# Asking head 0 for the first tile alone, and for its other tiles last

## The diff under test

Once the first tile's normalised tokens are turned, TensorE computes head 0's query and scores for these 128 tokens alone (`ask_first`, `match_first`), and VectorE makes only unit 0's indices before the units begin. Heads are then asked for all four tiles in the order 1, 2, ..., 7, 0: heads 1 and 2 at and in unit 0, the next five in units 1 to 5, and head 0, for the scores of tiles 1 to 3, in unit 6. Head 0's weights are loaded twice. The loads of the query weights, the stores of the scores and the waits follow that order. The turns of the late tiles move from unit 6's start to its middle, and the first late jobs from places 28 to 45 to places 30 to 46 (four places make a unit). Unit 0 now holds the retrieval of both unit 1 and unit 2.

```diff
@@ order of the late work
-TURN_PLACE = 6 * PLACES
+TURN_PLACE = 6 * PLACES + 2
-    places = [unit * PLACES + p for unit in range(7, 11) for p in (0, 1, 2)]
-    places += [11 * PLACES, 11 * PLACES + 1]
+    places = [30, 31, 32, 33, 34, 36, 37, 38, 40, 41, 42, 44, 45, 46]
@@ order of the heads
-        def route_head(i):
-            if 0 <= i < PH - LEAD:
-                return i + LEAD
+        def ordered(o):
+            if o < PH:
+                return (o + 1) % PH
+            return o
+        def order_of(head):
+            if head < PH:
+                return (head - 1) % PH
+            return head
+        def route(i):
+            if 1 <= i < PH - 1:
+                return i + 1
@@ sync
+            def load_wq(use):
+                b = use % WQ_BUFFERS
+                if use < WQ_BUFFERS:
+                    sp.wait_ge(product_done, FINAL * N_ALL + N_BRANCH)
+                elif use == WQ_BUFFERS:
+                    sp.wait_ge(first_query_done, 2)
...
+                head = 0 if use == 0 else ordered(use - 1)
+                sp.dma_start(wq[:, b], w_query[:, head % PH]).then_inc(wq_in[b], 16)
...
-                sp.wait_ge(scores_stored, 16 * (head + 1))
+                sp.wait_ge(scores_stored, 16 * (order_of(head) + 1))
...
-                if g == 22:
+                if g == 26:
                     sp.wait_ge(query_done, 2 * PH)
                     for c in range(STAGES):
                         load_chunk(c)
...
+                    if i == 0:
+                        load_wq(3)
+                        store_scores(0)
+                        load_wq(4)
+                        store_scores(1)
+                    o = route(i)
+                    if o is not None:
+                        store_scores(o)
+                        if o + 3 <= PH or PH + WQ_BUFFERS < o + 3 <= 2 * PH:
+                            load_wq(o + 3)
@@ tensor
-            for t in range(GT):
-                turn_h2(t)
-            for head in range(LEAD):
-                ask(2 * head)
-                ask(2 * head + 1)
-                match_keys(head)
+            def ask_first():
+                pe.wait_ge(h2T_ready, 1)
+                pe.wait_ge(wq_in[0], 16)
+                for c in range(2):
+                    for k in range(KO):
+                        last = pe.matmul(query[:, c, 0:P], wq[:, 0, k, c * P:(c + 1) * P], h2T[:, k, 0:P],
+                                         start=(k == 0), stop=(k == KO - 1))
+                    last.then_inc(first_query_done, 1)
+            def match_first():
+                pe.wait_ge(keys_in, 16)
+                pe.wait_ge(dve_taken, x2_taken(0, 0))
+                for c in range(2):
+                    pe.wait_ge(first_query_taken, c + 1)
+                    last = pe.matmul(first_match[:, c * NKEYS:(c + 1) * NKEYS], qhT[:, c, 0:P],
+                                     keys[:, c * NKEYS:(c + 1) * NKEYS], start=True, stop=True)
+                last.then_inc(first_match_done, 1)
+            turn_h2(0)
+            ask_first()
+            turn_h2(1)
+            match_first()
+            turn_h2(2)
+            turn_h2(3)
...
             for i in range(UNITS):
                 t, h = divmod(i, PH)
+                if i == 0:
+                    ask(0)
+                    ask(1)
                 if h == 0:
+                    if t == 0:
+                        pe.wait_ge(first_scores_ready, 1)
                     begin(t)
                 for p in range(PLACES):
                     late(i * PLACES + p)
+                    if i == 0 and p == 1:
+                        match_keys(0)
+                        ask(2)
+                        ask(3)
+                    if i == 0 and p == 2:
+                        match_keys(1)
+                    if route(i) is not None and p == 0:
+                        ask(2 * route(i))
+                        ask(2 * route(i) + 1)
+                    if route(i) is not None and p == 1:
+                        match_keys(route(i))
                     add_rows(i, range(2 * p * BATCH, 2 * (p + 1) * BATCH))
@@ scalar: before the units
+                take_h2T(0)
+                norm_x2(g, 2)
+                for c in range(2):
+                    act.wait_ge(first_query_done, c + 1)
+                    act.activation(qhT[:, c, 0:P], query[:, c, 0:P], ACT.Copy).then_inc(first_query_taken, 1)
+                take_h2T(1)
+                act.wait_ge(first_match_done, 1)
+                act.activation(mem.scores[:, 0], first_match.rearrange("p (c n) -> p c n", c=2), ACT.Copy).then_inc(
+                    first_scores_ready, 1)
+                norm_x2(g, 3)
+                take_h2T(2)
+                take_h2T(3)
+                numerators(0)
@@ scalar: in the units
+                    if i == 0 and b == 0:
+                        take_query(0)
+                    if i == 0 and b == 1:
+                        take_query(1)
+                    if i == 0 and b == 2:
+                        take_match(0)
+                    if i == 0 and b == 3:
+                        take_query(2)
+                    if i == 0 and b == 4:
+                        numerators(1)
+                        take_query(3)
+                    if i == 0 and b == 5:
+                        take_match(1)
@@ vector
-                for head in range(LEAD):
-                    best_of_sets(head)
-                    best_of_sums(head)
-                    indices(head)
-                    normalise(head)
+                best_of_sets(0)
+                best_of_sums(0)
+                indices(0)
+                normalise(0)
...
-                    if i + LEAD < UNITS:
+                    if i == 0:
+                        if b == 3:
+                            best_of_sets(1)
+                        if b == 4:
+                            best_of_sums(1)
+                        if b == 5:
+                            indices(1)
+                            normalise(1)
+                        if b == 6:
+                            best_of_sets(2)
+                        if b == 7:
+                            best_of_sums(2)
+                            indices(2)
+                    elif i + LEAD < UNITS:
                         if b == 5:
                             best_of_sets(i + LEAD)
```

More of the change, by code:

```diff
@@ L381, in build @@
         FINAL = EARLY - 1
+        first_match = bank[:, (N_OUT + GT) % BANKS, 0:2 * NKEYS]
         late_bank = [mem.banks[:, BANKS + n, :] for n in range(BANKS)]
@@ L471, in build @@
         out_stored = sem("out_stored")
+        first_query_done = sem("first_query_done")
+        first_query_taken = sem("first_query_taken")
+        first_match_done = sem("first_match_done")
+        first_scores_ready = sem("first_scores_ready")
         mixw_in = sem("mixw_in")
@@ L567, in stage_free, with store_scores @@
                 sp.wait_ge(split_ready, g * CHUNKS + (n + 1))
-            def load_wq(n):
-                b = n % WQ_BUFFERS
-                if n < WQ_BUFFERS:
+            def load_wq(use):
+                b = use % WQ_BUFFERS
+                if use < WQ_BUFFERS:
                     sp.wait_ge(product_done, FINAL * N_ALL + N_BRANCH)
-                elif PH <= n < PH + WQ_BUFFERS:
+                elif use == WQ_BUFFERS:
+                    sp.wait_ge(first_query_done, 2)
+                elif PH < use <= PH + WQ_BUFFERS:
                     sp.wait_ge(late_done, L_ALL)
                 else:
[L577 to L583, removed]
+                    sp.wait_ge(query_done, 2 * (use - WQ_BUFFERS))
+                head = 0 if use == 0 else ordered(use - 1)
+                sp.dma_start(wq[:, b], w_query[:, head % PH]).then_inc(wq_in[b], 16)
+            def store_scores(o):
+                sp.wait_ge(match_taken, o + 1)
+                sp.dma_start(scores_out[ordered(o), 1:].rearrange("t p c -> p t c"), key_scores[:, 1:, :]).then_inc(scores_stored, 16)
             def load_scores(i):
@@ L636, in group @@
                 sp.dma_start(hcur[:, 0, :], h2_out[0]).then_inc(hcur_in[0], 16)
-                store_scores(0)
-                load_wq(3)
-                store_scores(1)
             def load_x(t):
@@ L739, in late @@
                 if g == JOB_PLACES[L_ALL - 1] + 1:
-                    load_wq(PH)
                     load_wq(PH + 1)
+                    load_wq(PH + 2)
                 for t in range(GT):
@@ L857, in ask @@
             def ask(q):
-                head, c = divmod(q, 2)
-                pe.wait_ge(h2T_ready, (head // PH + 1) * GT)
-                pe.wait_ge(wq_in[head % WQ_BUFFERS], 16 * (head // WQ_BUFFERS + 1))
+                o, c = divmod(q, 2)
+                use = o + 1
+                pe.wait_ge(h2T_ready, (o // PH + 1) * GT)
+                pe.wait_ge(wq_in[use % WQ_BUFFERS], 16 * (use // WQ_BUFFERS + 1))
                 if q >= 2:
@@ L864, in ask @@
                 for k in range(KO):
```

(24 more changed lines are left out.)

## The computation

```python
def peer_ffn(x, w_q, keys_1, keys_2, u_tab, v_tab):
    q = (x @ w_q).reshape(B, S, PEER_HEADS, PEER_KEY_DIM)          # 8 heads, 256
    s1 = jnp.einsum('bshd,nd->bshn', q[..., :PEER_HALF], keys_1)   # 128 keys each
    s2 = jnp.einsum('bshd,nd->bshn', q[..., PEER_HALF:], keys_2)
    v1, i1 = lax.top_k(s1, PEER_TOPK)                              # 16 best of each set
    v2, i2 = lax.top_k(s2, PEER_TOPK)
    cand_s = (v1[..., :, None] + v2[..., None, :]).reshape(...)
    cand_i = (i1[..., :, None] * PEER_NKEYS + i2[..., None, :]).reshape(...)
    top_s, pos = lax.top_k(cand_s, PEER_TOPK)                      # 16 best sums
    idx = jnp.take_along_axis(cand_i, pos, axis=-1)
    gate = jax.nn.softmax(top_s, axis=-1)
    ...
    act = jax.nn.gelu(jnp.einsum('thkd,td->thk', u_tab[ib], xb)) * gb
    return jnp.einsum('thk,thkd->td', act, v_tab[ib])              # per block of 128 tokens
```

## Where the time went without the edit

| | us |
|---|---|
| median of 3 runs | 3201.84 (3201.29 to 3204.54) |
| profiled execution | 3196.8 |
| its span | 3195.0 |
| TensorE busy | 2825.6 (88%) |
| VectorE busy | 2289.3 (72%) |
| ScalarE busy | 587.4 (18%) |
| GpSimd busy | 1326.1 (42%) |
| DMA, mean over the span | 375 GB/s, 1197.97 MB |

### Profiler output for the unedited kernel

One profiled execution on the slowest core, in us unless ns is written; L12 is line 12 of the kernel. 1 busy time (PEld: TensorE's weight loads), 2 busy tenths in 40 slices (PEclk: granted clock), 3 DMA queues, 4 the chain that ended last, 5 costly groups with the idle time before them and its releaser, 6 DMA issues.

```text
span 3195.0 us, 24496 instructions
## 1 busy us (share of the span) xinstructions
PE 2825.6 (88%) x7566; PEld 1354.2 (42%) x7566; DVE 2289.3 (72%) x5635; ACT 587.4 (18%) x1125; POOL 1326.1 (42%) x1074
## 2 busy tenths in 40 slices
PE   8999899989999999899898999987777777777777
PEld 6777444434444444344343444433223232233222
DVE  1455476677688888887776777777777777777775
ACT  3321211131132233111112111111111111111110
POOL 3324143343344444433443434444444444444442
PEclk9999899999999999999999999999999999999999
DMA  4214599999999999999999999999999999999995
GB/s 148 80 61 145 217 421 421 394 419 411 399 386 419 420 412 418 419 414 396 418 381 422 404 422 421 421 421 420 421 420 421 421 421 420 421 421 421 421 419 242
DMA packets 196116, 1197.97 MB, mean 375 GB/s; under 512 B 20872, under 2 KB 36496, under 8 KB 62736
## 3 DMA queue, kind: packets, MB, share of 16 engines
q0 software_dynamic: 147456, 1073.81, 81.2%
q1 hardware_dynamic: 48528, 122.59, 10.3%
HBM read 1172.19 MB, written 24.13 MB: 374 GB/s over the span
## 4 chain that ended last, share of the span: by engine, by line
PE 51%; DMA 33%; DVE 11%; issue 3%; ACT 1%; POOL 0%; SPq 0%; DVEq 0%; ACTq 0%; POOLq 0%
DMA row<-in_experts,index 32%; PE banks L1195 27%; PE banks L865 6%; PE banks L1097 5%; DVE row L1799 3%; PE banks L922 2%; PE banks L923 2%; PE banks L924 2%; PE banks L1109 2%; PE banks L1119 2%; DVE diag L1680 1%; PE banks L1092 1%; DMA late_gates<-late_gates 1%; PE banks L878 1%; DVE ind L1512 1%
## 5 line engine op out<-in xcount | busy, mean ns | idle before, releaser
L1195 PE MATMUL banks<-row,diag 128*128 128x512 f32 x4096 | 1896.0, 616 | 334.2 <-DVE diag L1680 334.0
L816 POOL DMA_INDIRECT row<-in_experts,index x1024 | 1213.8, 1185 | 1612.0 <-PE banks L1195 1487.2
L1799 DVE CUSTOM_DVE_ANT_0 row<-row,hcur 128x1024 f32<-128x1024 f32 x1024 | 1234.1, 1224 | 569.6 <-DMA row<-in_experts,index 543.0
L1195 PEld LDWEIGHTS banks<-row,diag 128*128 128x128 f32 x4096 | 780.8, 196 | 1409.0 <-issue 870.0
L1420 ACT ACTIVATE gelu<-dots 128x2 f32<-128x2 f32 x512 | 104.2, 204 | 2127.5 <-DVE dots L1799 2127.4
L1680 DVE TENSOR_SCALAR diag<-params,gelu,gate 128x128 f32<-128x128 f32 x1024 | 307.4, 344 | 2.0 <-ACT gelu L1420 1.8
L865 PE MATMUL banks<-h2T,wq 128*128 128x512 f32 x512 | 224.1, 596 | 1.1 <-ACT h2T L1256 1.1
L797 POOL TENSOR_TENSOR w_low<-stage,w_high 128x1024 fp32r<-128x1024 f32 x46 | 112.1, 2437 | 210.5 <-ACT w_high L1249 210.5
L1097 PE MATMUL banks<-late_hT,late_stage 128*128 128x512 f32 x400 | 175.9, 593 | 0.3 <-ACT late_hT L1395 0.3
L865 PEld LDWEIGHTS banks<-h2T,wq 128*128 128x128 f32 x512 | 97.9, 192 | 123.9 <-issue 122.4
L1420 ACT ACT_TABLE_LOAD x101 | 129.6, 1283 | 1.8
(11 more groups left out here) (233 smaller groups left out, 1902.0 us busy)
## 6 DMA issues: line engine op xcount, KB each, us to landing
stage<-in_weights SPq DMA_DIRECT2D x38, 512.0 KB, 3.5
late_stage<-in_weights SPq DMA_DIRECT2D x38, 512.0 KB, 7.8
wq<-in_w_query SPq DMA_DIRECT2D x16, 1024.0 KB, 16.7
row<-in_experts,index POOLq DMA_INDIRECT x1024, 23.1
key_scores<-scores_out SPq DMA_DIRECT2D x16, 384.0 KB, 12.3
scores<-key_scores SPq DMA_DIRECT2D x48, 128.0 KB, 7.1
stage<-in_w_out SPq DMA_DIRECT2D x8, 512.0 KB, 3.7
xt<-merged_branches SPq DMA_DIRECT2D x8, 512.0 KB, 13.5
```

What stands on the lines that cost most here:

```text
L816: pool.indirect_dma_start(out=rows[s], out_offset=None, in_=experts_in, in_offset=bass.IndirectOffsetOnAxis(ap=mem.index[:, i % INDEXES, k ...
L1195: last = pe.matmul(y[i // PH % 2][:, c, :], mem.diag[:, n % DIAGS, :], rows[SLOT_OF[n]][:, D + c * GROUP:D + (c + 1) * GROUP], start=False ...
L1799: last = dve.tensor_tensor_reduce(out=u, in0=u, in1=hcur[:, t % 2, :], scale=1.0, scalar=0.0, op0=ALU.mult, op1=ALU.add, accum_out=mem.dot ...
```

## A guess before measuring

The prediction took the DMA stream of expert rows to bound the kernel behind the mixer. An 18 us earlier first gather, less 4, 2 and 4 us, gave 8 us faster: 3194 us, range 3185 to 3203 us.

## Timing with the edit

Run time stayed within half a per cent, up by 0.31%.

The changed kernel takes 3210.51 us (median, 3206.86 to 3213.46) against 3200.3 us for the kernel before (3197.14 to 3204.54) beside it: ratio 1.0031, 95% interval 1.0024 to 1.0038. It is slower by 10 us, where 8 us faster was forecast. The two profiled executions lie further apart than the medians: spans of 3211.7 and 3195.0 us, 16.7 us. So a difference read between these two traces overstates the typical one by some us.

A forecast was written before the change was run, and what follows sets the result against it.

The forecast's parts named there:

- The stall: Unit 6: VectorE waits nearly 20 us for head 0's stored and reloaded tile 1 scores; rows in flight cover most: minus 4 us.
- The premise that the end moves with the first gather: Expert stage: DMA engines are full from soon after the first gather, so the end moves with it; 18 us gained.
- The first gather: Ahead of the units: asking 128 tokens of head 0 first brings the first gather to 353.5 us, 18 us earlier.
- Unit 0: Unit 0: two asks stand between the rows' products, so ring slots come free late: minus 2 us.
- The eighth ask in unit 6: Unit 6: an ask for head 0's other tiles is added; about 44 us with an ask, 40 without: minus 4 us.
- the sum: Whole kernel: 18 - 4 - 2 - 4 = 8 us faster, 3194 us.
- The other side: Units 0 and 6: the ring drains, some 12 us each, about 3210 us; slower by over 0.2% given 0.13.

The follow-up runs named there:

- run 11: Not a follow-up run: the words belong to the sentence that the ring lets the gathers run 11 rows ahead of TensorE.

## Review

### Why the prediction was wrong

Below, a unit is 16 expert rows of one tile and head, the ring is the 11 slots that the gathers fill, an "ask" is the 13.7 us of TensorE matmuls for one head's queries of four tiles, and a "lead" is how much earlier the first dot product of a unit starts than in the kernel before.

**The main cause.** The changed kernel took 3210.51 us and the kernel before 3200.3. It is slower because head 0's scores for tile 1, computed in unit 6, were stored to DRAM (12.36 us) and loaded back (7.19 us) directly in front of VectorE's step for unit 8, for which it was the next thing in program order. VectorE stood for 19.1 us, and TensorE behind it for 15.2 us in one piece. With these scores taken straight from SBUF, and all else as in the change, the time was 3198.81 us: 11.7 us less, which is the whole slowdown of 10.2 us and a little more. The trace shows VectorE keeping strictly to its order: rows had landed, and it did none of their dot products while it waited. By the Trainium skill, PSUM — Partial Sum Buffer, section "Engine vs sequencer instructions", the queues of ScalarE, VectorE and GpSimd are strict first in, first out; the trace agrees, with 19.1 us of it.

**The stall was foreseen, and its price was wrong.** The prediction had the wait in unit 6 as nearly 20 us, which is what was measured, and then priced it at 4 us, since the rows in flight would cover most of it. The rows in flight keep the DMA engines busy, not TensorE. These are windows of the changed kernel (busy PE, PEld, DVE, ACT, POOL, then clock, DMA share, GB/s); VectorE's wait lies in the second:

```profile
664.00:672.00 8.00, 8.00 (x20) 3.54 (x19) 4.33 (x10) 0.80 (x2) 3.79 (x3) 1.00 0.42 141
675.00:700.00 25.00, 10.21 (x30) 4.63 (x28) 5.60 (x23) 4.19 (x7) 5.64 (x6) 0.76 1.01 415
700.00:704.00 4.00, 3.57 (x4) 1.50 (x5) 3.58 (x16) 3.80 (x7) 0.00 (x0) 0.50 0.70 273
704.00:708.00 4.00, 3.37 (x14) 1.84 (x13) 4.00 (x8) 1.64 (x3) 2.95 (x2) 0.89 0.34 84
```

During the wait the DMA share is 1.01, as the prediction had it. It dips ahead of the wait, where the ask had kept the ring's slots (0.42), and behind it (0.34 from 704 us), since a slot comes free only when TensorE has added its row, and GpSimd had got none from 686.4 to 704.5 us. What the wait took was TensorE's time. In the 88 us of units 6 and 7 TensorE was busy for 70.19 us, and for 82.46 with the scores taken from SBUF: 12.3 us of work put off, beside 11.7 us of time. The window behind these units tells why it wasn't recovered:

```profile
740.00:800.00 60.00, 60.00 (x141) 26.59 (x140) 38.02 (x98) 12.27 (x24) 18.43 (x16) 1.00 0.98 375
```

From there on TensorE is busy without a gap, with three late jobs of 6.87 us each beside the 27.5 us of a unit's rows. In the 460 us from 740 to 1200 us it was busy for 458.08 us in the kernel before and for all 460 in the changed one, so nothing can be caught up there. Where TensorE has time left later (333.71 of the 400 us from 2000 us in the changed kernel) the DMA share is 1.01, and the lag isn't made up either: it is 12.6 us at unit 13 and 16.7 at the last.

A part of the stall's price is TensorE's clock, which was granted at 0.50, the lower of its two levels, behind 15.22 us without a matmul. Eight matmuls on rows then took 5.90 us instead of 3.60:

```profile
681.61 3.60 PE L1237 MATMUL banks<-row,diag 128*128 128x512 f32 x8
700.43 5.90 PE L1237 MATMUL banks<-row,diag 128*128 128x512 f32 x8 [15.22 <-DVE diag L1753]
```

With the scores taken from SBUF, sixteen such matmuls took 10.07 us instead of 7.03 behind a wait of 4.14 us, so the clock isn't what sets the two kernels apart.

**The premise that the end moves with the first gather was wrong.** The first gather was forecast 18 us earlier and came 16.8 us earlier, so that step held. But the prediction read "the DMA engines are full" as "the DMA engines are the only bound" (of unit 6, whose row reads 419 GB/s and not 421). Units with an ask are bounded twice: in unit 5 of the kernel before TensorE was busy for 42.46 of 44 us while the DMA share was 1.00. The ring lets the gathers run 11 rows ahead of TensorE and no further. With the first tile's early ask alone put into the kernel before, and the two full asks left ahead of the units, the first gather came 17.6 us earlier and the time fell by 4.9 us (ratio 0.9984, 0.9975 to 0.9994), where the premise wants 15 or more.

**Unit 0 was put at 2 us and took 8.** A gather 16.8 us earlier left a lead of 9.0 us at unit 2. Between two rows of unit 0 TensorE now does a whole ask, and GpSimd waits for a slot meanwhile; this is the changed kernel's timeline:

```profile
383.74 13.90 PE L887 MATMUL banks<-h2T,wq 128*128 128x512 f32 x32
...
397.48 7.03 PE L1237 MATMUL banks<-row,diag 128*128 128x512 f32 x16
...
399.63 0.94 POOL L837 DMA_INDIRECT row<-in_experts,index  x1 [15.75 <-PE banks L1237]
```

During the next ask, at the head of unit 1, GpSimd again gets no slot for 13.4 us. The rows in flight run out, and from 435 to 445 us the DMA engines move 153 GB/s where they moved 422 before:

```profile
435.00:445.00 10.00, 10.00 (x36) 5.22 (x35) 2.61 (x7) 0.69 (x2) 3.75 (x4) 1.00 0.45 153
```

With unit 0's second ask cut by 12 us of matmuls, and the scores taken from SBUF, the kernel took 3194.7 us, a ratio of 0.9975 to the kernel before, where the one with only the scores taken from SBUF had 0.9996. Between the first gather and unit 2 it lost 4.4 us of its lead and the other 7.6. So this ask accounts for some 3 us of the loss, under half. What takes the rest stays open.

**The eighth ask in unit 6 was priced rightly, within the noise.** It was put at 4 us, from a unit with an ask (44 us) and one without (40 us). These are the lengths of the windows that were read; by the first gathers of the units they are 43.0 and 39.3 us, which comes to the same. Leaving out seven eighths of the ask, with the scores taken from SBUF, gained 3.4 us, with intervals that overlap.

**The places of the late work were left out of the sum.** Put alone into the kernel before, they cost 4.1 us (3204.17 us, ratio 1.0013, 1.0004 to 1.0023): more than one late job left units 6 and 7, where TensorE had gaps, for the stretch where it has none. By the runs the change is then an early start worth some 9 us up to unit 6, less some 3 for the ask, some 4 for the places and 12 for the round trip. That the sum comes out near the measured 10 us slower is arithmetic on medians that scatter by some us each, not a proof of each term.

**The other side was named, and its number is partly luck.** The prediction gave as the way to a slower kernel that the ring drains in unit 0 and again in unit 6 while VectorE waits for the scores, some 12 us each, at about 3210 us. The wait in unit 6 did cost about that, 11.7 us. Unit 0 took 8 us, though, and the 4 us of the places, which were in neither sum, make up the difference.

The sizes of two stores also bear on a page. In the changed kernel a store of 512 KB, issued at 345.56 us ahead of the first gather, landed in 3.0 us; the 384 KB of scores, issued among the gathers at 675.12 us, took 12.36 us. By the Trainium skill, DMA: Bandwidth & Descriptors, section "Anatomy of one DMA — SWDGE (gpsimd) path", a transfer on GpSimd's path has a fixed cost of about 2 us, most of it in the completion, and the rest goes by 436 GB/s; that would be about 3.2 us for 512 KB and 2.9 us for 384 KB, an estimate. The first store agrees, though SyncE issued it, and the second is four times over. That the rest of the 12.36 us is the wait behind the gathers is a reading of these two numbers; no run tested it.

### What to carry to other kernels

- When work is moved later, follow its result to its first reader in that engine's program order, and count every hop at its latency under load. Here 20 us of latency were harmless as long as the heads were asked in the order of their use, and head 0 moved to the end put them in front of an in-order engine that feeds all others; the copy in SBUF was there to be read.
- A buffer ring hides a stall of its producer, not of its consumer. Here the DMA engines stayed full through the stall and fell short only behind it, while TensorE lost its time at once. Such a loss is recovered only in a stretch where no engine on the way is full: here TensorE was, and after it the DMA engines.
- Full DMA engines don't show that the end moves with the first transfer. Look at each stage for a second engine near 100%.

### What was unexpected of the hardware

A store of 384 KB issued among a burst of first gathers took 21.76 us, in the kernel before with the early ask put in and ScalarE's order left as it was; the median of such stores in the kernel before is 12.3 us. Two loads of 512 KB issued 2 us ahead of it took 12.8 and 16.1 us, and a store of 512 KB issued at 345.48 us, ahead of the gathers, 2.6 us. A copy of ScalarE that waited for the 21.76 us store held up the first dot product of the expert stage to 392.9 us.
